# Order of the first expert gathers, the weight loads and the router's last product in a one-core mixture-of-experts block

## The edit

The sync engine waits, before it loads unit 5, until the first two gathers have landed. GpSimd no longer zeroes the four buffers of gathered rows, and starts the first four gathers before the last four list scatters. TensorE runs the router's product of the last tile before the listing product of the third pair of tiles. Rows of a gather buffer that no index names now keep what was there before; no result is scattered from them.

```diff
@@ sync engine
+            for h in range(2):
+                sp.wait_ge(gath[h], 16)
             load_unit(5, expert_of(stream[5][2]))
             for n in range(7, len(stream)):
                 load_unit(n, expert_of(stream[n][2]))
@@ GpSimd
             for h in range(2):
                 gp.wait_ge(x2_st[h], 32 * TH)
-            for h in range(4):
-                gp.memset(xg[h], 0.0)
-            gp.drain()
-            enlist(TILES // 2 - 1)
             gp.wait_ge(S["slots_ready"], 1)
...
             for i in range(4):
                 gather(i)
+            enlist(TILES // 2 - 1)
             for i in range(PASSES):
                 if i + 4 < PASSES:
                     gp.wait_ge(S["xt_tr"], i + 1)
@@ TensorE
             x2_turn(TILES - 1)
+            router(TILES - 1)
             listing(TILES // 2 - 2)
-            router(TILES - 1)
             places(TILES // 2 - 1)
```

## The program it belongs to

```python
x = x + gt1 * hybrid_mixer(h, ...)                 # ends with concat(y_a, y_b, y_c) @ w_out
h = rmsnorm(x, g_norm2[l]) * (1.0 + sc2) + sh2
x = x + gt2 * moe(h, router_w, router_b, exp_w1[l], exp_w3[l], exp_w2[l])
return rmsnorm(x, g_final)

def moe(h, router_w, router_b, w1, w3, w2):
    logits = xt @ router_w + router_b
    probs = softmax(logits)                        # best group of 8 experts, then its best two
    ...
    # for each expert e, over the rows xb of the tokens that chose it:
    (silu(xb @ w1[e]) * (xb @ w3[e])) @ w2[e]
    ...
    out = einsum('nk,nkd->nd', weights, y_assign)
```

## Baseline

| what | before |
|---|---|
| median time | 1165.42 us |
| the profiled execution's own time | 1166.22 us |
| its span | 1164.5 us |
| TensorE (PE) busy | 1047.4 us (90%) |
| VectorE (DVE) busy | 394.7 us (34%) |
| ScalarE (ACT) busy | 198.7 us (17%) |
| GpSimd (POOL) busy | 106.8 us (9%) |
| granted TensorE clock, 505 to 550 us | 0.50 |
| granted TensorE clock, 550 to 560 us | 0.74 |
| granted TensorE clock, 560 to 650 us | 1.00 |
| DMA share, 515 to 530 us | 0.00 to 0.01 |
| DMA share, 530 to 535, 535 to 540, 540 to 545 us | 0.85, 0.91, 1.01 |
| DMA share, 560 to 580 us | 0.86 |
| TensorE's waits from 560 to 1100 us, in total | 0.8 us |
| the weight queue's waits for TensorE, 500 to 800 us | 238.0 us |

### Its profile

The page is one execution under the profiler, slowest core; times in us unless marked ns, Lnnn a source line. Parts: engine busy times, 40 slices in busy tenths (PEclk is TensorE's granted clock), DMA queues, the critical chain, the costliest instruction groups (busy, mean ns, idle before and its releaser), DMA issues.

```text
span 1164.5 us, 11977 instructions
## 1 busy us (share of the span) xinstructions
PE 1047.4 (90%) x4616; PEld 611.4 (53%) x4616; DVE 394.7 (34%) x827; ACT 198.7 (17%) x435; POOL 106.8 (9%) x135
## 2 busy tenths in 40 slices
PE   4798999999999999943999999999999999999920
PEld 2487888878896555532444443444444344444410
DVE  2588543426631355551111211211111121121137
ACT  5611125222221121110100100100010010010002
POOL 2000000002100010123010010001001001000013
PEclk9899999999999999955999999999999999999975
DMA  9829311112132662137688999999999999997446
GB/s 370 305 73 343 130 37 37 39 53 91 37 127 91 235 252 92 55 127 261 244 308 329 391 422 387 426 397 405 399 405 416 372 427 385 408 375 302 165 199 243
DMA packets 52555, 295.76 MB, mean 254 GB/s; under 512 B 11129, under 2 KB 23434, under 8 KB 36114
## 3 DMA queue, kind: packets, MB, share of 16 engines
q1 hardware_dynamic: 43634, 274.00, 60.3%
q0 software_dynamic: 7712, 16.80, 3.7%
q10 hardware_dynamic: 1152, 4.19, 0.9%
HBM read 278.55 MB, written 25.85 MB: 261 GB/s over the span
## 4 chain that ended last, share of the span: by engine, by line
PE 87%; DMA 5%; DVE 3%; issue 1%; DVEq 1%; ACT 1%; POOL 1%; SPq 0%; ACTq 0%; POOLq 0%
PE bank L1044 22%; PE bank L1068 11%; PE bank L937 10%; PE bank L1049 8%; PE bank L1074 4%; PE bank L778 3%; PE bank L773 3%; PE bank L775 3%; PE bank L774 3%; PE bank L779 3%; PE bank L780 3%; PE bank L1030 2%; DMA arena<-in_x_dram 1%; PE bank L732 1%; PE bank L955 1%
## 5 line engine op out<-in xcount | busy, mean ns | idle before, releaser
L1044 PE MATMUL bank<-arena 128*128 128x512 f32 x576 | 255.9, 600 | 1.6 <-ACT arena L1295 1.6
L1044 PEld LDWEIGHTS bank<-arena 128*128 128x128 f32 x576 | 109.2, 192 | 145.3 <-issue 143.3
L1068 PE MATMUL bank<-arena 128*128 128x512 f32 x288 | 127.9, 597 | 1.7 <-issue 1.7
L937 PE MATMUL bank<-arena 128*128 128x512 f32 x256 | 114.6, 602 | 0.1
L1049 PE MATMUL bank<-arena 128*64 128x512 f32 x448 | 99.2, 595 | 0.0
L1303 ACT ACTIVATE arena<-bank 128x512 f32<-128x512 f32 x25 | 14.9, 597 | 470.1 <-PE bank L1044 334.2
L778 PE MATMUL bank<-low_r 128*128 128x256 f32 (+1 forms) x320 | 93.7, 293 | 0.0
L779 PE MATMUL bank<-low_r 128*128 128x256 f32 (+1 forms) x320 | 90.8, 284 | 0.0
L780 PE MATMUL bank<-low_r 128*128 128x256 f32 (+1 forms) x320 | 90.8, 284 | 0.0
L1068 PEld LDWEIGHTS bank<-arena 128*128 128x128 f32 x288 | 53.2, 190 | 63.8 <-issue 62.3
L773 PE MATMUL bank<-low_r 128*128 128x512 f32 x192 | 78.1, 407 | 4.9 <-DVE arena L1448 3.7
(11 more groups left out here) (246 smaller groups left out, 1131.0 us busy)
## 6 DMA issues: line engine op xcount, KB each, us to landing
arena<-in_exp_w_dram SPq DMA_DIRECT2D x96, 2048.0 KB, 11.2
arena<-in_w_ada_dram SPq DMA_DIRECT2D x24, 1024.0 KB, 9.1
low<-in_w_in_dram SPq DMA_DIRECT2D x11, 1024.0 KB, 5.5
arena<-y_dram SPq DMA_DIRECT2D x3, 2048.0 KB, 17.1
arena<-in_x_dram SPq DMA_DIRECT2D x2, 2048.0 KB, 7.8
arena<-in_w_out_dram SPq DMA_DIRECT2D x2, 2048.0 KB, 8.7
arena<-in_x_dram SPq DMA_DIRECT2D x8, 512.0 KB, 3.6
x_dram<-arena SPq DMA_DIRECT2D x8, 512.0 KB, 2.6
```

The costliest lines, as they stand in the source:

```text
L937: mm = pe.matmul(bank[2 * (t % 2) + n][:], yT[:, t, k, :], wout[n][:, k, :], start=(k == 0), stop=(k == KD - 1))
L1044: mm = pe.matmul(out_[:], x[:, k, :], ws[0][:, k, :], start=(k == 0), stop=(k == KD - 1))
L1068: mm = pe.matmul(bank[5 + j][:], hT_sb[:, k, :], ws[0][:, k, cols], start=(k == 0), stop=(k == KF - 1))
```

## A guess before measuring

Bound by one chain, from the last tile's router to the first expert product; router order, memset and gather savings start TensorE's transposes 19 us earlier, all expected at the end: 1146.5 us, range 1142.5 to 1151.

## Measured

The edit saved 1.4% of the run time.

The changed kernel takes 1148.79 us (median of 4 runs, 1148.29 to 1149.35), the kernel before 1165.39 us (median of 4). The ratio is 0.9857, with a 95% interval of 0.984 to 0.9874: 16.6 us less, where the forecast was 19.

What follows compares the result with a forecast made beforehand.

Steps and rivals of the forecast that it cites:

- The gather's new duration: First gather, 13.96 us before: with weights held and the list scatters behind it, estimated at 3.5 to 5 us.
- The sum to 526.6 us: Chain to TensorE's first transposes: gather starts near 522.8 us, transposes at about 526.6 instead of 545.66, 19 us less.
- The router's product: Last tile's router product on TensorE, run from 505.71 us behind a listing product: swapping them saves about 3.3 us.
- The memsets: A 3.72 us VectorE operation ended with the gather buffers' memset; without the memset about 3.5 us go.
- The gather's issue: Indices ready about 522.6 us; no longer behind four list scatters, the first gather starts near 522.8 instead of 531.66.
- The lead of the weights: Weights 5, 7, 8 start about 528 us; first needed at 563, lands within 15 us of starting; lead should be kept.
- The half clock: TensorE's half clock, left about 6 us after the first dense products began, should be left as long after them again.

Runs made afterwards that it cites:

- the zeroed variant: The changed kernel with the four memsets of the gather buffers back on GpSimd, ahead of the gathers: 1147.50 us, ratio 0.9841 to the kernel before.

## Afterwards

### Why the prediction was right in sum, and where its steps were off

**The main cause.** The largest part of the gain is that the first gathered rows no longer move at the same time as weights that nobody needs yet. Of the 17.86 us by which the way from the last store of normed rows to the first expert product is shorter, 9.80 are the first gather. In the kernel before, three 2 MB weight loads started at 530 us, the gather was issued at 531.66 us and landed after 13.96 us, and TensorE stood idle for it. With the wait of the weight queue added to the kernel before, and nothing else, the gather landed in 5.88 us, the way was 8.08 us shorter, and the kernel took 1158.05 instead of 1165.38 us. With that wait taken out of the changed kernel, the gather took 11.36 instead of 4.16 us, the way was 7.19 us longer, and the kernel took 1156.08 instead of 1148.79 us. By the medians it is 7.3 us of 16.6 both ways; the second figure is the looser one, as the four runs without the wait lie between 1153.75 and 1159.61 us. What is shown is that weights in flight slow the gather; whether they do it on the DMA engines, at a share of 0.92 to 1.01 meanwhile, or in the memory that both read was not separated. The Trainium skill (DMA: Bandwidth & Descriptors, section "Queues, rings and completion order") says that each DMA engine takes turns between the queues that have work for it, a packet at a time. The trace agrees as far as the gather gets through at all while weights are queued; its price here was a factor of 2.7 (11.36 against 4.16 us).

**The gather's new duration** was put at 3.5 to 5 us, and is 4.16. The prediction took the whole drop for one term, weights held and list scatters behind it. The runs divide it: the weight queue's wait alone gave 8.1 of the 9.8 us, and with the four list scatters ahead of the gather, no weights moving, it took 6.48 instead of 4.16 us. The sum to 526.6 us uses 3.8 us for the gather, so that it was sized 0.4 us too small there.

**The router's product** ahead of the listing product was to save 3.3 us. Counted from the last store of normed rows, it starts 3.3 us earlier (3.94 us after it instead of 7.26), and with the order put back the way to the first product was 3.49 us longer and the kernel took 1152.61 us, 3.8 us more than the changed one. The step held, but it left out what else the order does. With the memsets in place it was worth more: the way was 6.77 us shorter with the router's product first than with it late (32.90 against 39.67), and the kernel took 1147.50 instead of 1154.82 us. So the order is the second large part of the gain: its own 3.3 us, and the 3.6 us of an operation that it moved away from the memsets (next step).

**The memsets** were to give back 3.5 us, because a VectorE operation of 3.72 us ended with them. The 3.5 us did appear, but in the changed kernel they don't come from leaving the memsets out. With the memsets put back into the changed kernel it took 1147.50 us, no more than without. The early router product had already moved that operation to 507.83 us, while the memsets start only at 511.02 us, when the list scatters of the third pair of tiles have been issued. With the router's product late again, the operation took 0.17 us without memsets and 3.74 us with them. So the saving needs one of the two edits, the reorder or the removal, and having both brings it only once. The prediction read the collision rightly and booked it on the memsets, when it was a cost of two things meeting; that the sum came out is because it counted the 3.5 us once. The Trainium skill (SBUF — State Buffer, section "SBUF: two separate sides") says that VectorE and GpSimd share a pair of ports, which whichever starts first locks for its whole instruction while the other is blocked, and that an operation with two inputs in SBUF is concerned only against a GpSimd operation that reads SBUF. The trace agrees on the latter: a memset only writes, and the operations with two tensors kept 0.17 to 0.23 us beside the memsets. The one that was held, at 3.74 us, has a single tensor and a number as sources. By the same section it would have to run in a mode that uses two ports, which the trace does not show. The trace differs in how long: the section's lock lasts for one instruction, while here the operation was held until all four memsets had ended, 3.66 us, although its record begins 0.05 us ahead of the first of them. There the measurement decides.

**The gather's issue** was put 0.2 us after its indices were there, against 2.2 us before. It came 1.0 us after them (1.18 us after the start of the operation that writes them, where it had been 2.41), so leaving GpSimd's queue of list scatters gave 1.24 us and not 2.0. This is the term that was sized too large.

**The lead of the weights** was expected to hold, and did. The wait for the second gather ended at 531.0 us and the first held load was issued at 532.2 us instead of 528. It landed 11.7 us later, near 544 us. TensorE has no wait for weights from 525 to 1090 us. The prediction had this load needed at 563 us, after 582 before. By the order of the stream, the product that starts at 564.35 us in the changed kernel (582.38 before) begins with unit 4, and unit 5 has the second half of its 13.73 us, from an estimated 571.2 us on. So the margin was about 27 us, more than the 20 us that the prediction's figures leave.

**The half clock** was expected to last as long as before. Before, the first expert product started at 549.23 us, and the clock was 0.50 (1.2 GHz) until 555 us and 0.98 from 555 to 560, so it rose about 6 us after that start. In the changed kernel the product started at 532.53, and the clock was 0.50 until 535 us and 0.92 from 535 to 540, so it rose about 3 us after the start. This step missed, to the good: the product took 1.33 us less (8.74 instead of 10.07). What differs ahead of it: TensorE had stood idle for 17 us before and for 6 us after. The idle time alone does not order the kernels, though. With the weight queue's wait added to the kernel before, TensorE had stood idle for 8.9 us and the clock rose 4.8 us after the product's start; with the list scatters first in the changed kernel it had stood idle for 9.6 us and the clock rose after 3.0 us. What sets the rise stays open.

**The sum.** By the two traces it is 3.32 for the router's order, 3.55 for the operation that was held, 1.24 for the issue and 9.80 for the gather: 17.91, where the way from the last store of normed rows to the first product is 17.86 us shorter. With 1.33 for the product, 19.2 us were gained from the last store on. The spans differ by 17.1 us. The rest went in two places that the prediction had no term for. One is 1.16 us ahead of the last store, nearly all of it in the first 45 us; the changed kernel's profile has a clock of 0.90 instead of 0.94 in the first 30 us. That is not the change: in eight profiles this store is issued between 498.45 and 500.18 us, and at 498.62 us in the profile of the changed kernel with its list scatters first, which is the same program up to there. The other is 1.0 us at the very end, and it came with the change, as every kernel without the memsets has it. As the medians differ by 16.6 us and the spans of the two profiles by 17.1, the 2.3 us by which the median missed the forecast can't be divided exactly. In the forecast's own terms, 0.8 us were missing at the issue of the gather and 0.4 us at the gather, 1.3 us came unforeseen from the clock, and 1.0 us was lost at the end; that these partly cancel is luck.

### What to carry to other kernels

A bulk prefetch that starts while a short transfer on the critical path is in flight should wait for it, if the prefetch has slack: here a wait on two gathers was worth 7.3 us and made TensorE wait for no weights, since the first held load landed an estimated 27 us before it was needed. When one operation ends together with one on another engine, ask which of the two could move: once either moves, removing the other gains nothing, so such savings must not be added up, and a reorder can be worth more than the time by which it moves its own operation (6.77 against 3.3 us here). In a queue that one engine works through in order, put what the critical path waits for first; work that nobody waits for cost 1.3 us of issue time, and made the transfer behind it 2.3 us longer.

### What the runs showed of the hardware that was not expected

A single VectorE operation on 2 values per partition was held for 3.74 us by four memsets of GpSimd in a row (3.66 us together); it did not get in between them. It took 3.72 us in the kernel before and 3.70 us in that kernel with the weight queue's wait added, where the same memsets took 3.65 and 3.64 us.

Without the weight queue's wait, the changed kernel's time was not steady: 1153.75 to 1159.61 us in four runs, where the changed kernel spans 1.1 us. That the gather lands sooner or later from one execution to the next is a guess: only the slowest of the four was profiled.

From the start of VectorE's last operation to the end of the span, the four kernels with memsets of the gather buffers need 4.66 to 4.72 us and the four without them 5.68 to 5.73. The last operation is the same, and the DMA engines are done about 1.2 us before the end in the zeroed variant and 2.2 us before it in the changed kernel. It is as large as most of the 1.29 us by which the median of the zeroed variant is below that of the changed kernel. The eight kernels were profiled once each, and they fall into these two groups without exception. The profile has no record of what fills that microsecond, and its cause stays open.
